# One engine order for 256 expert units: all u units, then all v units

**Profiler page.** One profiled execution on the slowest core, in us unless ns is written; L12 is line 12 of the kernel. 1 busy time (PEld: TensorE's weight loads), 2 busy tenths in 40 slices (PEclk: granted clock), 3 DMA queues, 4 the chain that ended last, 5 costly groups with the idle time before them and its releaser, 6 DMA issues.

```text
span 2515.6 us, 40073 instructions
## 1 busy us (share of the span) xinstructions
PE 2293.0 (91%) x16551; PEld 2161.1 (86%) x16551; DVE 1404.2 (56%) x1850; ACT 837.1 (33%) x727; POOL 224.7 (9%) x119
## 2 busy tenths in 40 slices
PE   5599969899996667999999999999999999999997
PEld 0288639788986657999999999999999999999997
DVE  3345556643899996555545445454454544545458
ACT  0221333222333454333433333333243333423331
POOL 0000000000664762000000000000000000000000
PEclk8799979999998889999999999999999999999998
DMA  9867765557443335555555454445545445444552
GB/s 405 350 283 294 288 241 207 184 201 269 168 145 115 134 134 188 202 180 183 183 173 177 157 187 169 169 168 172 185 155 182 168 157 196 162 164 168 175 177 77
DMA packets 103865, 483.56 MB, mean 192 GB/s; under 512 B 8224, under 2 KB 47520, under 8 KB 48288
## 3 DMA queue, kind: packets, MB, share of 16 engines
q1 hardware_dynamic: 59616, 430.35, 46.4%
q10 hardware_dynamic: 43952, 49.14, 5.8%
q0 software_dynamic: 144, 1.73, 0.2%
HBM read 455.41 MB, written 25.47 MB: 191 GB/s over the span
## 4 chain that ended last, share of the span: by engine, by line
PE 75%; DVE 12%; issue 6%; DMA 4%; ACT 2%; POOL 1%; ACTq 0%; DVEq 0%; SPq 0%; POOLq 0%
PE ps L1321 14%; PE ps L1322 13%; PE ps L1327 13%; PE ps L1498 11%; PE ps L1497 11%; PE ps L1505 11%; DMA raw<-in_w_stream_dram 4%; PE ps L1346 2%; DVE mix L1178 2%; DVE mix L1124 1%; DVE mix L1126 1%; DVE mix L1179 1%; ACT w_hi L531 1%; DVE mix L1095 1%; DVE mix L1092 1%
## 5 line engine op out<-in xcount | busy, mean ns | idle before, releaser
L1321 PE MATMUL ps<-act_hi,w_hi 128*128 128x288 f32 x2944 | 816.9, 305 | 69.1 <-ACT w_hi L531 37.2
L1322 PE MATMUL ps<-act_lo,w_hi 128*128 128x288 f32 x2944 | 811.4, 301 | 0.0
L1321 PEld LDWEIGHTS ps<-act_hi,w_hi 128*128 128x128 f32 x2944 | 570.9, 194 | 89.2 <-issue 84.1
L539 ACT ACTIVATE w_hi<-raw 128x2048 fp32r<-128x2048 f32 x216 | 412.6, 1910 | 507.7 <-PE ps L1498 387.5
L1322 PEld LDWEIGHTS ps<-act_lo,w_hi 128*128 128x128 f32 x2944 | 569.5, 193 | 0.1
L819 DVE TENSOR_TENSOR w_lo<-raw,w_hi 128x2048 fp32r<-128x2048 f32 x204 | 467.0, 2289 | 173.3 <-ACT w_hi L539 165.0
L1497 PE MATMUL ps<-gw_hi,w_hi 128*128 128x288 f32 x2048 | 552.2, 296 | 2.6 <-ACT w_hi L531 2.6
L1498 PE MATMUL ps<-gw_lo,w_hi 128*128 128x288 f32 x2048 | 552.6, 297 | 0.0
L1327 PE MATMUL ps<-act_hi,w_lo 128*128 128x288 f32 x2944 | 423.3, 296 | 6.6 <-POOL w_lo L450 6.3
L1327 PEld LDWEIGHTS ps<-act_hi,w_lo 128*128 128x128 f32 x2944 | 402.5, 189 | 7.8 <-POOL w_lo L450 7.5
L1497 PEld LDWEIGHTS ps<-gw_hi,w_hi 128*128 128x128 f32 x2048 | 384.5, 188 | 2.9 <-ACT w_hi L531 2.9
(11 more groups left out here) (171 smaller groups left out, 1149.5 us busy)
## 6 DMA issues: line engine op xcount, KB each, us to landing
raw<-in_w_stream_dram SPq DMA_DIRECT2D x408, 1024.0 KB, 4.9
gates_dense<-mix ACTq DMA_DIRECT2D x18, 1024.0 KB, 3.9
gates_in<-gates_dense ACTq DMA_DIRECT2D x16, 1152.0 KB, 8.7
x<-in_x_dram ACTq DMA_DIRECT2D x1, 2304.0 KB, 15.5
gelus<-acc ACTq DMA_DIRECT2D x2, 1152.0 KB, 5.5
gel<-gelus ACTq DMA_DIRECT2D x16, 144.0 KB, 5.0
out_dram<-acc SPq DMA_DIRECT2D x4, 576.0 KB, 2.8
out_dram<-mix POOLq DMA_DIRECT2D x1, 1692.0 KB, 8.2
```

What stands on the lines that cost most here:

```text
L539: nc.scalar.activation(w_hi[:, place(n) % SPL, :], raw[:, n % RAW, :], ACT.Copy).then_inc(hi_ready, 1)
L1321: mm(bank(b, T), w_hi[:, s, w], act_hi[:, c, :], start=c == 0, stop=False)
L1322: n = mm(bank(b, T), w_hi[:, s, w], act_lo[:, c, :], start=False, stop=False)
```

**Old kernel.**

| what | value |
|---|---|
| measured time, median of 3 runs | 2521.39 us (2514.7 to 2525.78) |
| profiled execution, its own time | 2517.36 us |
| span of the profile | 2515.6 us |
| PE busy | 2293.0 us, 91% |
| DVE busy | 1404.2 us, 56% |
| ACT busy | 837.1 us, 33% |
| POOL busy | 224.7 us, 9% |
| mean rate of the DMA | 192 GB/s |

**Computes.**

```python
q = (hp @ wq).reshape(Tp, 8, 2, 128)
s = einsum('thpd,hpnd->thpn', q, keys)
s1, i1 = top_k(s[:, :, 0], 16); s2, i2 = top_k(s[:, :, 1], 16)
cand = s1[..., :, None] + s2[..., None, :]
cidx = i1[..., :, None] * 128 + i2[..., None, :]
top, sel = top_k(cand.reshape(Tp, 8, 256), 16)
eidx = take_along_axis(cidx.reshape(Tp, 8, 256), sel); gates = softmax(top)
act = gelu(einsum('td,ted->te', xb, eu[ib]))
out = einsum('te,ted->td', wb * act, ev[ib])
```

**Modification.** All 128 u units now come first, unrolled, and the 128 v units after them: one group, then a loop of seven turns of 16 units, then the last group. VectorE makes every low part itself; between two of them it does a few steps of the choice of experts, then of the one-hots (eight tokens a step), until about `ROUTE_US` microseconds of them, by the costs that the steps `yield`, are issued. GpSimd keeps only `pair_indices`. Each block of eight tokens has its gate matmuls between two u units, and their copies follow on ScalarE a unit later. The gelus of all groups go to DRAM and come back, a group of eight tiles at a time, into buffers that the activations or a low part had. The first group is gated during u units 116 to 124, and each v group gates the tiles of the next. The weight loads are unrolled, and `row` finds each unit in the stream, whose layout is unchanged. The constants `EARLY` and the functions below are the core of the diff:

```diff
 NG = P // EG
-EARLY = (2, 3, 0, 1)
-NE = len(EARLY) * EG
-ND = NE - 8
-V0 = M0 + NE
-B0 = V0 + 3 * EG
-NU = V0 + 2 * P - NE
+EARLY = (0, 1, 2, 3)
+V0 = M0 + P
+NU = V0 + P
...
-SCORES_AT = (None, 0, 9)
-ROWS_AT = (None, 6, 15)
-LISTS_AT = (6, 15, 20)
-EXPS_AT = (9, 18, 20)
-TURN_AT = (12, 20, 22)
-GATED = (0, 2, 3, 3, 3, 2, 1, 1)
 TCH = 16
 NCH = T // TCH
+BT = 8
+NBT = T // BT
+ROUTE_US = 3.7
+GATE0_AT = 116
+TILES = ((0, 1), (2,), (3,), (4,), (5,), (6,), (7,), ())
...
 def u_unit(g):
-    return M0 + EARLY.index(g) * EG if g in EARLY else B0 + 2 * EG * (g - 4)
+    return M0 + EG * g
 def v_unit(g):
-    return V0 + EG * g if g < 3 else B0 + EG + 2 * EG * (g - 3) if g < NG - 1 else NU - EG
+    return V0 + EG * g
+def row(u):
+    if u < M0 + len(EARLY) * EG:
+        return u
+    g, k = divmod(u - M0, EG)
+    late = M0 + (len(EARLY) + 3) * EG
+    if g < NG:
+        return late + 2 * EG * (g - 4) + k
+    g -= NG
+    return M0 + (4 + g) * EG + k if g < 3 else late + 2 * EG * (g - 3) + EG + k if g < NG - 1 else M0 + 2 * P - EG + k
...
-        gates_in = sb("gates_in", [P, 2, NCH, EG, TCH])
+        gates_in = sb("gates_in", [P, 2, NCH, EG * TCH])
-        gel = sb("gel", [P, 2, T])
...
-        gelu_dram = nc.dram_tensor("gelus", (2, P, EG, T), F, kind="Internal").ap()
+        gelu_dram = nc.dram_tensor("gelus", (NG, P, EG, T), F, kind="Internal").ap()
+        def gel_in(g):
+            return gw_lo[:, 1].bitcast(F) if g == 0 else act_hi[:, g % 2 * EG:(g % 2 + 1) * EG, :].bitcast(F)
...
+            for u in range(RAW, NU):
                 if plain(u - RAW):
                     sp.wait_ge(pe_unit, u - RAW + 1)
                 else:
-                    wait_low(sp, lo_pool, lo_ready, u - RAW)
-                sp.dma_start(raw[:, u % RAW, :], w_stream[u]).then_inc(raw_in[u % RAW], 16)
...
+                    sp.wait_ge(lo_ready, lows(u - RAW))
+                sp.dma_start(raw[:, u % RAW, :], w_stream[row(u)]).then_inc(raw_in[u % RAW], 16)
...
-            lo_units(P0, M0 + LISTS_AT[0])
-            pair_indices(0)
-            lo_units(M0 + LISTS_AT[0], M0 + LISTS_AT[1])
-            pair_indices(1)
-            lo_units(M0 + LISTS_AT[1], M0 + LISTS_AT[2])
-            pair_indices(2)
-            lo_units(M0 + LISTS_AT[2], P1)
...
-            def times_gates(i):
-                for h in range(4):
-                    pool.wait_ge(pairs_ready, i * 4 + (h + 1))
-                    g = idT[:, 2, bass.ds(i * 32 + 8 * h, 8)].unsqueeze(2).to_broadcast([P, 8, P])
-                    nc.gpsimd.tensor_tensor(one2[:, h], one2[:, h], g, ALU.mult).then_inc(onehots_ready, 1)
-            with pool.Fori(0, T // 32) as i:
-                times_gates(i)
+            for i in range(TT):
+                pair_indices(i)
...
+            def route(i):
...
+                for n in range(2 * H):
+                    h, p = n // 2, n % 2
+                    top16(sc[0:r, n, :], sc2[0:r, n % 2, :], topv[0:r, h, p, :], topi[0:r, h, p, :].bitcast(U32))
+                    yield 1.6
...
+            def until(unit):
+                while now[0] < unit:
+                    yield None
...
+            def onehots(i):
+                s = i % 4
+                def col(j):
+                    return idT[:, j, BT * i:BT * i + BT].unsqueeze(2).to_broadcast([P, BT, P])
+                at_least(dve, gmm, 2 * (i - 3))
+                ch.done(V.tensor_tensor(one1[:, s], wide, col(0), ALU.is_equal))
+                link(V.tensor_tensor(one2[:, s], wide, col(1), ALU.is_equal))
+                V.tensor_tensor(one2[:, s], one2[:, s], col(2), ALU.mult).then_inc(onehots_ready, 1)
+                made["ones", i] = now[0]
+            def choose():
+                for i in range(TT):
+                    if i:
+                        yield from until(made["lists", i - 1] + 2)
+                    yield from route(i)
+                    yield from until(made["dif", i] + 2)
+                    gates_of(i)
+                    yield 0.8
+                for i in range(TT):
+                    yield from until(made["sel", i] + (2 if i < TT - 1 else 3))
+                    choice_out(i)
+                    yield 0.6
+                dve.wait_ge(idT_ready, TT)
+                for i in range(NBT):
+                    if i:
+                        yield from until(made["ones", i - 1] + 1)
+                    onehots(i)
+                    yield 3.7
+            def gated(tile, g, k, par, turn):
+                if k == 0:
+                    dve.wait_ge(gate_in[par], turn)
+                    dve.wait_ge(gelu_in[par], turn)
+                src = gel_in(g)
+                at_least(dve, gw_ready, tile - 1)
+                V.tensor_tensor(prod[:, k % 2, :].rearrange("p (c t) -> p c t", t=TCH), src[:, k, :].rearrange("p (c t) -> p c t", t=TCH),
+                                gates_in[:, par, :, k * TCH:(k + 1) * TCH], ALU.mult).then_inc(prod_done, 1)
+            def gated_low(tile, k, par):
+                dve.wait_ge(gwhi_ready, tile + 1)
+                V.tensor_tensor(gw_lo[:, par, k, :], prod[:, k % 2, :], gw_hi[:, par, k, :].bitcast(F),
+                                ALU.subtract).then_inc(gw_ready, 1)
+            steps, left = choose(), 0.0
+            for n in range(P):
+                now[0] = n
+                lo(M0 + n + 1)
+                if GATE0_AT <= n < GATE0_AT + EG:
+                    k = n - GATE0_AT
+                    gated(k, 0, k, 0, 16)
+                    if k:
+                        gated_low(k - 1, k - 1, 0)
+                if n == GATE0_AT + EG:
+                    gated_low(EG - 1, EG - 1, 0)
+                left = min(left + ROUTE_US, ROUTE_US)
+                while left > 0:
+                    cost = next(steps, None)
+                    if cost is None:
+                        break
+                    left -= cost
...
+            def v_group(lo_of, tile, par, turn, unit, units, uses, last=None):
+                start = isinstance(uses, int) and uses == 0
+                if not start:
+                    for b in range(4):
+                        dve.wait_ge(vbank_free[b], uses)
+                for k in range(EG):
+                    lo_of(k)
+                    for j in TILES[k] if last is None else ():
+                        gated(tile + j, 2 - par, j, par, turn)
+                    dve.wait_ge(vhalf_done, units + (k + 1))
+                    for h in range(2):
+                        c = 2 * k + h
+                        if h == 1:
+                            dve.wait_ge(pe_unit, unit + (k + 1))
+                        if start:
+                            n = V.tensor_copy(acc[:, c, :], bank(2 + c % 4, T))
+                        else:
+                            n = V.tensor_tensor(acc[:, c, :], acc[:, c, :], bank(2 + c % 4, T), ALU.add)
+                        n.then_inc(vbank_free[c % 4], 1)
+                    for j in TILES[k] if last is None else ():
+                        gated_low(tile + j, j, par)
...
+            v_group(lambda k: lo(v_unit(0) + k + 1), EG, 1, 16, v_unit(0), 0, 0)
+            with dve.Fori(0, NG // 2 - 1) as i:
+                for j in range(2):
+                    g = 1 + j
+                    v_group(lambda k: lo_next(v_unit(g), i, 2 * EG, k), i * (2 * EG) + (g + 1) * EG, j, i * 16 + 32,
+                            i * (2 * EG) + v_unit(g), i * (2 * EG) + g * EG, i * (DC // 2) + g * DC // 4)
...
+            def store_gelus(g):
+                wait_evacuated(act, ZP + (g + 1) * EG)
+                act.dma_start(gelu_dram[g], gelq[:, g % 2 * EG:(g % 2 + 1) * EG, :]).then_inc(gelu_out[g % 2], 16)
+            def gate_rows(i):
+                c, h = i // 2 % 2, i % 2
+                if h == 0:
+                    at_least(act, stage_out[c], i // 4 * 16)
+                for q in range(2):
+                    act.wait_ge(gmm, i * 2 + q + 1)
+                    t0 = 8 * h + 4 * q
+                    nc.scalar.activation(stage[:, c, :, t0:t0 + 4].rearrange("p n t -> p t n"),
+                                         bank(4 + 2 * h + q).rearrange("p (t n) -> p t n", n=P),
+                                         ACT.Copy).then_inc(gcopied, 1)
+                if h == 1:
+                    act.wait_ge(gcopied, i * 2 + 2)
+                    act.dma_start(gates_dram[i // 2], stage[:, c, :, :]).then_inc(stage_out[c], 16)
...
+            def load_gelus(g, dst, par):
+                act.dma_start(dst, gelu_dram[g]).then_inc(gelu_in[par], 16)
+            def gated_high(tile, k, par):
+                act.wait_ge(prod_done, tile + 1)
+                nc.scalar.activation(gw_hi[:, par, k, :], prod[:, k % 2, :], ACT.Copy).then_inc(gwhi_ready, 1)
+            score_rows(0)
+            for n in range(P):
                 hi(M0 + n + 1)
                 act.wait_ge(pe_unit, M0 + n + 1)
-                early_gelu(n)
...
+                for i in range(NBT):
+                    if n == made["ones", i] + 2:
```

(213 more changed lines are left out.)

431 lines of the change are left out of this document (177 added, 254 removed).

**Estimate beforehand.** The prediction took TensorE to bound the kernel nearly everywhere, except around the choice of experts and gate table. Its sum was 2521 - 105 + 12 + 4 + 5 = 2437 us, between 2405 and 2475 us.

**After the run.** Run time went down by 5.6%.

The changed kernel takes 2379.22 us (2377.09 to 2379.26, 3 runs) against 2521.39 us; the ratio is 0.9438 with a 95% interval of 0.9411 to 0.9466. The profiled span is 2375.1 us against 2515.6 us, 140.5 us shorter.

A forecast was written before the change was run, and what follows sets the result against it.

The forecast's parts named there:

- the holes: TensorE's holes and slow clock around the choice of experts, gate table and first gating: about 105 us to be saved.
- VectorE has the room: In units with a block's one-hots, VectorE's low part and three passes take 6.0 us, below a unit's 6.4 us.
- The slow second comparison: One-hots on VectorE: its 2.86 us was put down to GpSimd working at the same time, gone after the change.
- the pace: Choice of experts put between low parts: it spreads over some 45 units, of which enough come before unit 116.
- The rival of the forecast: VectorE's passes take 2.86 us, choice steps likewise longer; some 90 units held up, about 2540 us; chance of slower 0.04.
- the turns of the loop: TensorE's loop: a jump costs about 3.6 us, and seven turns instead of six add 4 us.
- the gate matmuls: Gate matmuls between units still take TensorE's time, slower one by one than the unit's: 12 us added.
- What came back: Imperfect fits of the steps, the late load of the second group's gelus and the transposes: perhaps 5 us added.
- The added traffic: Extra traffic of the gelus runs beside a DMA share of 0.52 and should cost nothing.

**Why the forecast was right on the side and 58 us short.**

**The main cause.** The kernel is 142 us faster mainly because TensorE no longer stands while VectorE chooses the experts and makes the gate table. The progress of both kernels can be compared by the matmuls of the u units' `act_lo` line: the 1,264th comes at 784.4 us instead of 819.0, the 1,408th at 843.0 us instead of 1025.4. So the choice gives 34.6 us and the gate table 147.8 us, of which 63 us go to its own 576 matmuls, which the changed kernel does later: 84.8 us. With a wait of 2.6 us that the old kernel had at its first v units these are 122 us. Of the gate table's part 55 us are shown by a run (next paragraph); the choice's part rests on the count. A second cause, which was not foreseen, is TensorE's loop: with 16 instead of 32 units in its body the jumps cost nothing, and that gives 30 us. What comes back is a hole of 10.5 us before the v units: 122 + 30 - 10.5 = 141.5 us, against 140.5 us between the two spans.

**What was right: the holes.** The forecast counted the matmuls missing from a full pace between 700 and 1050 us and took them for about 105 us. The old kernel lost 182.4 + 2.6 us there against the changed one, and 576 gate matmuls at the pace of 0.133 us assumed then are 77 us, so on the same footing the holes were 108 us. With the gate table made in a stage of its own again, and all else as changed, the kernel took 2434.3 us, 55 us more; the other 30 us of the stage's gain are left to the new form of the one-hots: a block follows the last one after 3.5 us instead of 4.0 us, which is 16 us for 36 blocks, and the rest was not taken apart.

**What was right: VectorE has the room.** The forecast was 2.29 us for a low part and three passes of 1.25 us. Measured were 2.29 us and 1.22 us a pass, so a unit with a block takes 6.0 us on VectorE where TensorE needs 8.1 us. The slow second comparison (2.86 us) was put down to GpSimd working at the same time. With GpSimd gone the same pass took 1.22 us even when all blocks followed each other on VectorE. The trace of the kernel before holds the comparison with nothing else changed: the first of these passes, at 824.7 us with GpSimd idle, took 1.21 us, the next, beside GpSimd's product, 2.92 us. The choice of experts shows it too (start us, length us):

```profile
754.00 1.83 DVE L1124 TENSOR_TENSOR mix<-iota,mix 128x1600 f32<-128x1600 f32 x1
759.17 16.94 POOL L450 TENSOR_TENSOR w_lo<-raw,w_hi 128x2048 fp32r<-128x2048 f32 x3 [5.58 <-ACT w_hi L531]
759.57 5.89 DVE L1124 TENSOR_TENSOR mix<-iota,mix 128x1600 f32<-128x1600 f32 x1
771.66 1.82 DVE L1127 TENSOR_REDUCE mix<-mix 128x32 f32<-128x1600 f32 x1
781.54 1.82 DVE L1124 TENSOR_TENSOR mix<-iota,mix 128x1600 f32<-128x1600 f32 x1
```

A pass of 1.83 us took 5.89 us while GpSimd made three low parts, and 1.82 us again when it was idle. On average this pass took 3.78 us in the old kernel's choice of experts and 1.82 us in the changed one's, so taking the low parts from GpSimd shortened the choice itself, which the forecast did not count. By the Trainium skill, "SBUF — State Buffer", section "Who interferes with whom", a VectorE instruction with two inputs in SBUF contends with a GpSimd instruction that reads SBUF; the traces agree, with 2.86 us beside GpSimd and 1.22 us without it.

**What was right: the pace.** The rival of the forecast, that VectorE would hold up the units, is real when the steps are not spread: with the choice done in lumps the kernel took 2491.4 us, 112 us more, and TensorE waited 101.5 us in three pieces. Spread at 3.7 us a unit it waits for no low part long enough to show.

**The step that failed: the turns of the loop.** The forecast took a turn of TensorE's loop for a fixed price of 3.6 us, the wait at the jump, counted seven turns instead of six, and added 4 us. Both the size and the sign were off. A jump of the old loop cost 6.0 us, because a slow start followed the wait: the first matmuls came every 0.24 us instead of 0.13 us. Written out without the loop, the old kernel took 2492.4 us against 2522.3 us, 30 us less. And a jump of the new loop costs nothing, because its body is half as long: with a body of 32 units instead of 16 the changed kernel took 2395.8 us, 16.6 us more, for only two jumps, and moved 2.13 MB instead of 1.47 MB of instructions. This step is 34 us of the 58 us missed. The prediction's low end of 2405 us would have moved to 2371 us with it.

By the Trainium skill, "Runtime: NRT & Kernel Launch", section "Instruction fetch mechanics", TensorE has room for 2,048 instructions, filled in blocks of 16 KiB, and a taken branch whose target isn't in the current window of two pages waits for a fetch. A body of 16 units is 16 x 96 = 1,536 matmuls and weight loads, one of 32 units 3,072. The traces agree with the blocks (130 packets for 2.13 MB), and with the wait where the body is longer than the room. They don't agree with a window of two pages, which by the 256 instructions that the section gives for a block would be 512: the jump back over 1,536 had no wait.

**The second step that failed: the gate matmuls.** The forecast added 12 us because it took the matmuls of the gates for slower than a unit's. They were that in the old stage, 88.7 us busy for 576 or 0.154 us each, but at a clock of about 0.86; with the stage alone again in the changed kernel, at a clock of 1.00, it was 73.2 us or 0.127 us each. Between units they take 0.109 us each, less than the 0.133 us of a matmul of 288 columns. 576 x (0.109 - 0.133) = -14 us where +12 us stood, 26 us in all.

**What came back** was forecast as 5 us and is about 10.5 us, nearly all at the start of the v units: ScalarE waits until the last gelus have landed in DRAM, issues the load of the second group, and only then rounds the weights of the second v unit. The chain of waits of the changed kernel shows it (start us, length us, what):

```profile
1522.17 2.12 PE ps L1264 x16
1524.32 0.42 ACT acc L1141
1524.81 5.58 DMA gelus<-acc
...
1530.84 0.45 ACTq L1164
1531.32 5.01 ACTq L1168
1536.45 1.92 ACT w_hi L984
1538.41 0.61 PE ps L1424
```

TensorE waits 7.7 us in it, and with the slow clock behind it the 50 us around it hold 298 matmuls instead of 377, which is 10.5 us. The forecast put the cost at the load of the gelus as such, not at a weight unit queued behind it on the same engine. The terms, taken as measured, give 2521 - 108 - 14 - 30 + 10.5 = 2379.5 us against 2379.2 us.

The added traffic cost nothing that shows: with 33 MB more, the v units run at 376 matmuls in 50 us, the pace of before.

**What to carry to other kernels.**

When one engine bounds the kernel and another has free time in every unit, cut the second engine's serial stages into steps and deal them out between units by their measured durations; done in lumps, the same work cost 112 us more here. Price a loop's turn by the length of its body on the engine that jumps, with the slow start behind the wait: 30 us for five jumps with 32 units in the body, 16.6 us for two, nothing for the jumps with 16. And at a seam between phases, look at what is queued on the issuing engine ahead of the next weights.

**What was not expected of the hardware.**

A loop body of 1,536 matmuls and weight loads jumped back without any wait and was loaded once (1.47 MB of instructions in the whole run), one of 3,072 waited at every jump, 3.6 us on average in the old kernel and 4.7 us in the changed one with its loop lengthened, and was loaded every time (2.13 MB).

The granted clock stayed at 1.00 in a stretch where TensorE was busy for only 57.75 of 100 us, where the longest of its waits was 1.5 us; in the old stage it was 0.85 with TensorE busy for 86 of 140 us and gaps up to 3.0 us. Behind the wait of 3.6 us at the first jump of the old loop it was 0.50, the lower level of 1.2 GHz, and the matmuls came every 0.24 us:

```profile
1394.00:1397.00 3.00, 3.00 (x15) 3.00 (x14) 0.00 (x0) 0.00 (x0) 0.00 (x0) 0.50 0.90 328
```

VectorE's passes with two inputs were up to three times as long while GpSimd worked (5.89 us against 1.83 us), but not every pass beside it was slow: a reduction with one input took 1.82 us either way, and a first comparison that had begun at 829.82 us, before GpSimd's product did at 830.08 us, took 1.21 us.
